# Moved transposes, two more homes for weight chunks, and chunks in halves, in a one-layer hybrid decoder step on eight cores

## The chip, the cores and the metric

The kernel runs on the eight cores of one Trainium2 chip, as one program; each core has its own part of the tokens and streams all the weights itself. The metric is the device time in microseconds (us) of the slowest core. A profile is one execution as the hardware profiler recorded it. PE is TensorE, DVE is VectorE, ACT is ScalarE, POOL is GpSimd and SP is SyncE, which here only issues DMAs.

## The reference

One layer of a decoder, for a prompt of 512 tokens and 8 single decode tokens, with width 2048, in f32:

```
h = rms_norm(x, norm_mix);  z = h @ w_in                      # 2048 x 7168
q_a, k_a, v_a, q_r, f_r, i_r, g_r = split(z)
o_att = attention of 8 heads: two softmaxes a head, q and k normed and roped,
        weights = softmax_1 - lam * softmax_2, decode tokens over a paged past of 256 keys
o_rnn = gated linear recurrence of 8 heads, state 128 x 128, decay sigmoid(f_r)
x = x + concat(norm(o_att), norm(o_rnn) * silu(g_r)) @ w_out   # 2048 x 2048
g = rms_norm(x) @ w_gate                                       # 2048 x 5632
x = x + (silu(causal_conv3(g)) * (rms_norm(x) @ w_up)) @ w_down
x = x + sigmoid(rms_norm(x) @ w_ple_gate) * (p @ w_ple_proj)
```

The outputs are x, the keys and values, the state of the recurrence and the last rows of the convolution.

## The kernel before, in words

**The stream.** 224 weight chunks pass through each core in a fixed order, c = 0 to 223: 0 to 55 of `w_in`, 56 to 71 of `w_out` (`C_OUT` = 56), 72 to 159 of gate and up (`C_FFN` = 72), 160 to 203 of down (`C_DOWN`), 204 to 223 of the last gate and its projection (`C_PLE`, the projection's four chunks are half as large). A full chunk is 128 x 4 x 512 f32, 1,048,576 bytes. SP issues its DMA (`weights`, L546) into a raw slot (`RAW_SLOTS`, `RAW_RING`: 13 slots in the long run; a slot comes free when the subtraction of the chunk before in it is done). ACT rounds the raw chunk to `w_hi` (`high`, L891), DVE subtracts it from the raw one to get `w_lo` (`low`, L1213), and PE multiplies both parts: a product of exact f32 is hi x hi + lo x hi + hi x lo. Two, later three, split slots hold the pairs; ACT waits for PE's use of the pair that was there.

**Two kinds of chunk.** In `w_in` a window chunk is multiplied with all 512 tokens of the core's window (48 matmuls, L766 and L767), an own chunk with the core's 68 rows only (12 matmuls, L749, L750 and L756). All chunks from `w_out` on are own chunks.

**Small tasks.** Transposes, scores, recurrence steps and so on (`small`: transposes at L579, scores at L615, past scores `ps` at L622) are put between two chunks by a table written by hand (`AFTER`, `put_after`): `sT` and `s5` turn the weights of the past, `kT` the keys, `khT` the decayed keys. They go through three scratch banks in rotation, so task n needs that the reader of task n - 3 (ACT's or DVE's copy) is done. On ACT and DVE the work of a chunk stands in a fixed order too: `empty` and `later` do the large pieces behind a chunk, and `small` reads the banks. `scratch_first` says in which of the chunks the banks are read before the next rounding. DVE makes the weights of the past (L1385 to L1388) at the chunks of `PAST_WEIGHTS_AT`.

```
def scratch_first(c):
    return c + 1 in WINDOW or c in HASTE
```

**Start and end.** PE runs 27 warm-up matmuls (L841) while the first chunk lands. The last chunk alone is rounded and subtracted in two halves, each awaited by itself.

Of the kernel before, what the change touches and what calls it, by code (L numbers as in the profile page):

```python
# [23 lines left out]
P = 128  # L24
D = 2048
# [78 lines left out]
def scratch_first(c):  # L104


    return c + 1 in WINDOW or c in HASTE


HASTE = [C_FFN - N_OUT + n + 1 for n in range(N_OUT)] + [C_DOWN + DOWN_CHUNKS * (n + 1) + (2 if n < N_OUT - 1 else 1) for n in range(N_OUT)]  # L110

# [14 lines left out]
RAW_SLOTS = [("kept", 0)] * 3 + [("decay", C_OUT - 1), ("fa", C_OUT), ("consts", C_OUT - 3), ("fb", C_OUT + 1)]  # L126
RAW_SLOTS += [(f"window {i}", C_OUT + 1 + 3 * i) for i in (1, 2, 3) for _ in range(2)]
RAW_FROM = [c for _, c in RAW_SLOTS]
RAW_WHERE = [where for where, _ in RAW_SLOTS]
# [3 lines left out]
def ring(first):  # L133

    out, last, uses = [], [None] * len(first), [0] * len(first)
    for c in range(C_END):
        s = min((s for s in range(len(first)) if first[s] <= c), key=lambda s: (-1 if last[s] is None else last[s], s))
        out.append((s, uses[s], last[s]))
        last[s], uses[s] = c, uses[s] + 1
    return out  # L140


RAW_RING, SPLIT_RING = ring(RAW_FROM), ring(SPLIT_FROM)

# [54 lines left out]
WARM = 27  # L199
# [98 lines left out]
def program(nc, a, o):  # L298
    ctx, mix_ctx, late_ctx, first_ctx, early_ctx, turned_ctx = [ExitStack() for _ in range(6)]
# [51 lines left out]
    kT = sb("kT", [P, HEADS, SEQ], F32, mix_ctx)  # L351
    gate_place = sb("gate_place", [P, 2 * KT * M], F32, mix_ctx)
    score = sb("score", [M, 2, SEQ], F32, mix_ctx)
    past = sb("past", [P, 2, PAST_KEYS], F32, mix_ctx)
# [39 lines left out]
    from_past = past[:, 1, 0:P]  # L394
    g_silu = gate_place[0:M, 0:HEADS * P]
    r_sq = past[0:M, :, :].rearrange("p a b -> p (a b)")[:, 0:HEADS * P]
    a_sq = past[0:M, 0, 0:COLS]
# [43 lines left out]
    turned_ctx.close()  # L441

# [67 lines left out]
    def _(sync):  # L510
        def weights(c):
# [8 lines left out]
            elif RAW_WHERE[s] == "fa":  # L520

                sync.wait_ge(b_full, task("or", NG - 1)[1])
            elif RAW_WHERE[s] == "decay":
# [30 lines left out]
        for c in range(C_END):  # L554
# [22 lines left out]
    def _(pe):  # L577
# [3 lines left out]
        def small(what, *i):  # L581
# [115 lines left out]
            elif what == "av":  # L697

                pe.wait_ge(*emptied("V", n, BANKS - 1))
                for j in range(GH):  # L700
                    pe.wait_ge(*read("wT", n * GH + j))
                    out, w = slice(j * P, (j + 1) * P), kT[:, n * GH + j, :]
# [38 lines left out]
        def rows_chunk(c, bank, hi, lo, first, last, at):  # L741

            (w_h, w_l), n = parts(c), row_tiles(c)
            for k in range(n):
                if c == C_END - 1 and k == 0:
                    pe.wait_ge(flag("last_half_hi"), 1)
                elif k == (n // 2 if c == C_END - 1 else 0):
                    pe.wait_ge(hi_ready, c + 1)
                pe.matmul(bank[0:M, :], hi[:, at + k, :], w_h[:, k, :], start=first and k == 0, stop=False)  # L749
                pe.matmul(bank[0:M, :], lo[:, at + k, :], w_h[:, k, :], start=False, stop=False)  # L750
            for k in range(n):
                if c == C_END - 1 and k == 0:
                    pe.wait_ge(flag("last_half_lo"), 1)
                elif k == (n // 2 if c == C_END - 1 else 0):
# [85 lines left out]
        for _ in range(WARM):  # L840
            pe.matmul(B[0][:, 0:P], all_ones, all_ones, start=True, stop=True)  # L841
# [36 lines left out]
    def _(act):  # L878
# [14 lines left out]
        def high(c):  # L893
# [11 lines left out]
            if c < C_END - 1:  # L905
                func(flat(parts(c)[0], c), flat(raw(c), c), ACT.Copy).then_inc(hi_ready, 1)
            else:
                h = CK * COLS // 2
                act.wait_ge(flag("last_half_in"), 16)
                func(flat(parts(c)[0], c)[:, 0:h], flat(raw(c), c)[:, 0:h], ACT.Copy).then_inc(flag("last_half_hi"), 1)  # L910
                act.wait_ge(landed[raw_at], 16 * (use + 1))
# [108 lines left out]

        def later(c):

# [778 lines left out]
```

## Time and profile before

| | us |
|---|---|
| median of 3 runs | 1015.26 |
| lowest and highest run | 1015.19, 1015.92 |
| the profiled execution, its own time | 1012.75 |
| its span on the slowest core (core 7) | 1011.0 |
| spans of all cores | 1004.5 to 1011.0 |
| PE busy on core 7 | 983.6 |
| DVE busy | 675.7 |
| ACT busy | 607.9 |
| POOL busy | 173.8 |

A span runs from the first to the last recorded instruction of a core, the time of a run has a little around it. Busy times overlap. A busy share is a mean over stages that differ, so that the rows are best read by stretches: the part up to some 500 us, where the chunks of `w_in` are multiplied, and the part behind it.

### The profile page before, as it was taken

The numbers are of one execution on the slowest core, as the hardware profiler recorded it, in microseconds if no ns is written. First come the engines' busy times: TensorE is split into PE (matmuls) and PEld (weight loads), VectorE is DVE, ScalarE is ACT, GpSimd is POOL, SyncE is SP. The second block draws the span as 40 slices with busy tenths as digits, with TensorE's granted clock in tenths as the row PEclk, the third lists the DMA queues.
The fourth block names the chain that finished last, engine by engine and source line by source line (L and its number), as shares of the span: only waits on it lengthen the run. The fifth ranks groups of instructions, "written<-read, shape, count | busy, mean of one in ns | idle before, by whom it ended". The sixth has DMA issues, their size and how long they took to land.

```text
span 1011.0 us, 11328 instructions; the slowest of 8 cores (1004.5 to 1011.0 us)
## 1 busy us (share of the span) xinstructions
PE 983.6 (97%) x4590; PEld 662.1 (65%) x4590; DVE 675.7 (67%) x604; ACT 607.9 (60%) x574; POOL 173.8 (17%) x141
## 2 busy tenths in 40 slices
PE   8999997999999999999999999999999999999987
PEld 7877776777777777777865566666666655555544
DVE  4847266468343583424259899988888777778877
ACT  4664473465332654315367888877888776666675
POOL 0100504110000000000110056666333320000000
PEclk9999998999999999999999999999999999999999
DMA  9636553344423334276889999999999999999993
GB/s 283 206 125 208 193 178 130 125 168 157 155 94 104 125 132 180 84 227 212 278 222 319 342 347 336 334 343 346 332 343 343 332 339 345 341 338 343 346 314 142
DMA packets 37547, 247.93 MB, mean 245 GB/s; under 512 B 5213, under 2 KB 5553, under 8 KB 9140
## 3 DMA queue, kind: packets, MB, share of 16 engines
q1 hardware_dynamic: 33928, 238.71, 69.8%
q0 software_dynamic: 3568, 8.51, 3.0%
q8 instruction: 36, 0.59, 0.2%
q14 instruction: 15, 0.12, 0.1%
HBM read 244.44 MB, written 2.81 MB: 245 GB/s over the span
## 4 chain that ended last, share of the span: by engine, by line
PE 69%; DMA 21%; ACT 4%; DVE 4%; issue 2%; SPq 0%; ACTq 0%; DVEq 0%
PE product L766 27%; PE product L756 9%; PE product L749 9%; PE product L750 9%; PE product L767 8%; DMA w_raw<-in_w_down 7%; DMA w_raw_window<-in_w_ple_gate 6%; DMA w_raw_window<-in_w_down 3%; DMA w_raw_window<-in_w_up 3%; ACT w_hi L891 3%; DVE w_lo L1213 3%; PE scratch L579 2%; DMA w_raw<-in_w_in 1%; PE scratch L615 1%; PE scratch L675 1%
## 5 line engine op out<-in xcount | busy, mean ns | idle before, releaser
L1213 DVE TENSOR_TENSOR w_lo<-w_raw,w_hi 128x2048 fp32r<-128x2048 f32 (+1 forms) x93 | 214.7, 2313 | 185.5 <-ACT w_hi L891 185.3
L891 ACT ACTIVATE w_hi<-w_raw 128x2048 fp32r<-128x2048 f32 (+1 forms) x96 | 177.6, 1851 | 161.4 <-PE product L766 85.8
L1213 DVE TENSOR_TENSOR w_lo<-w_raw_window,w_hi 128x2048 fp32r<-128x2048 f32 (+1 forms) x78 | 177.9, 2292 | 36.6 <-ACT w_hi L891 36.5
L891 ACT ACTIVATE w_hi<-w_raw_window 128x2048 fp32r<-128x2048 f32 (+1 forms) x79 | 146.1, 1860 | 47.6 <-DMA w_raw_window<-in_w_down 21.3
L749 PE MATMUL product<-w_hi,h2T_hi 128*68 128x512 f32 x416 | 164.7, 396 | 0.6 <-ACT w_hi L891 0.5
L750 PE MATMUL product<-w_hi,h2T_lo 128*68 128x512 f32 x416 | 163.9, 394 | 0.0
L766 PE MATMUL product<-w_hi,hT_hi 128*128 128x512 f32 x384 | 154.5, 402 | 3.2 <-ACT w_hi L891 3.2
L766 PE MATMUL product<-w_hi,hT_lo 128*128 128x512 f32 x384 | 152.1, 396 | 0.0
L756 PE MATMUL product<-w_lo,h2T_hi 128*68 128x512 f32 x416 | 113.5, 395 | 1.3 <-DVE w_lo L1213 1.3
L766 PE MATMUL product<-w_lo,hT_hi 128*128 128x512 f32 x384 | 93.5, 396 | 0.0
L766 PEld LDWEIGHTS product<-w_hi,hT_hi 128*128 128x128 f32 x384 | 72.9, 190 | 26.9 <-issue 6.4
L756 PEld LDWEIGHTS product<-w_lo,h2T_hi 128*68 128x68 f32 x416 | 56.6, 138 | 42.8 <-DVE w_lo L1213 6.0
L766 PEld LDWEIGHTS product<-w_hi,hT_lo 128*128 128x128 f32 x384 | 72.9, 190 | 16.7 <-issue 0.5
L766 PEld LDWEIGHTS product<-w_lo,hT_hi 128*128 128x128 f32 x384 | 72.5, 189 | 17.0
L749 PEld LDWEIGHTS product<-w_hi,h2T_hi 128*68 128x68 f32 x416 | 57.6, 138 | 38.6 <-ACT w_hi L891 1.6
L750 PEld LDWEIGHTS product<-w_hi,h2T_lo 128*68 128x68 f32 x416 | 57.5, 138 | 36.0
L749 PE MATMUL product<-w_hi,act_hi 128*68 128x512 f32 x176 | 69.6, 395 | 0.4 <-ACT w_hi L891 0.2
L750 PE MATMUL product<-w_hi,act_lo 128*68 128x512 f32 x176 | 69.3, 394 | 0.0
L756 PE MATMUL product<-w_lo,act_hi 128*68 128x512 f32 x176 | 49.7, 404 | 4.5 <-DVE w_lo L1213 4.0
L767 PE MATMUL product<-hT_hi,w_hi 128*128 128x512 f32 x128 | 52.7, 411 | 0.0
L767 PE MATMUL product<-hT_lo,w_hi 128*128 128x512 f32 x128 | 51.6, 403 | 0.0
L891 ACT ACT_TABLE_LOAD x34 | 43.6, 1283 | 7.8 <-PE scratch L594 6.5
(262 smaller groups left out, 1330.2 us busy)
## 6 DMA issues: line engine op xcount, KB each, us to landing
w_raw<-in_w_in SPq DMA_DIRECT2D x53, 1024.0 KB, 5.9
w_raw_window<-in_w_gate SPq DMA_DIRECT2D x21, 1024.0 KB, 21.8
w_raw_window<-in_w_up SPq DMA_DIRECT2D x21, 1024.0 KB, 21.9
w_raw_window<-in_w_down SPq DMA_DIRECT2D x19, 1024.0 KB, 33.9
w_raw<-in_w_up SPq DMA_DIRECT2D x11, 1024.0 KB, 22.7
w_raw<-in_w_down SPq DMA_DIRECT2D x11, 1024.0 KB, 33.5
w_raw<-in_w_gate SPq DMA_DIRECT2D x9, 1024.0 KB, 18.3
w_raw_window<-in_w_ple_gate SPq DMA_DIRECT2D x7, 1024.0 KB, 30.8
```

Source lines behind the costliest of these rows:

```text
L579: return pe.transpose(out, in_, ident[0:n, 0:n])
L615: mm = pe.matmul(bank[0:M, :], qT[half, n, :], kT[half, n, :], start=True, stop=True)
L675: mm = pe.matmul(bank[:, j * P:(j + 1) * P], khT[:, j, t, :], tok[:, t, j * P:(j + 1) * P], start=t == 0, stop=t == TILES - 1)
L749: pe.matmul(bank[0:M, :], hi[:, at + k, :], w_h[:, k, :], start=first and k == 0, stop=False)
L750: pe.matmul(bank[0:M, :], lo[:, at + k, :], w_h[:, k, :], start=False, stop=False)
L756: mm = pe.matmul(bank[0:M, :], hi[:, at + k, :], w_l[:, k, :], start=False, stop=last and k == n - 1)
L766: return pe.matmul(banks[b][:, :], x[:, part], ws[:, k, :], start=first, stop=stop)
L767: return pe.matmul(banks[b][:, :], ws[:, k, part], x, start=first, stop=stop)
L891: return nc.scalar.activation(out, in_, f, **kw)
L1213: dve.tensor_tensor(flat(lo, c)[:, h:], flat(raw(c), c)[:, h:], flat(hi, c)[:, h:].bitcast(F32), ALU.subtract).then_inc(lo_ready, 1)
```

## The change

Six edits go together.

1. 9 warm-up matmuls more, which PE issues when ACT's first part of the activations (`hT_hi`) is ready.
2. DVE makes the weights of the past one chunk later (`PAST_WEIGHTS_AT`, + 3 for + 2), behind the rope of the second key group; `sT` and `s5` move from chunk 18 to 22 (first group) and from 26 to 28 (second).
3. At two chunks (`EAGER`, 30 and 44) ACT reads the banks of `khT` ahead of the rounding and of the `tok` copies.
4. Raw slots get a chunk from which and one until which they are used. Two more pass through the list: `keys` (chunks 52 to 70) in the place of keys no longer used and `queries` (chunk 55). `x_mine` and `p_mine`, the core's own rows, are issued by POOL.
5. From `C_DOWN` on each full chunk is rounded in two halves, subtracted in two halves, and PE waits for each half.
6. The last norm's sum, logarithm and exponential stand at chunks `C_PLE`, `C_PLE` + 1 and `C_PLE` + 2, where all stood at `C_PLE` + 1.

```diff
 def scratch_first(c):
-    return c + 1 in WINDOW or c in HASTE
+    return c + 1 in WINDOW or c in HASTE or c in EAGER
+EAGER = [later_than("F", g, 4) - 1 for g in range(NG)]
+def in_halves(c):
+    return c >= C_DOWN and row_tiles(c) == CK
...
-RAW_SLOTS = [("kept", 0)] * 3 + [("decay", C_OUT - 1), ("fa", C_OUT), ("consts", C_OUT - 3), ("fb", C_OUT + 1)]
-RAW_SLOTS += [(f"window {i}", C_OUT + 1 + 3 * i) for i in (1, 2, 3) for _ in range(2)]
+RAW_SLOTS = [("kept", 0, C_END)] * 3 + [("decay", C_OUT, C_END), ("fa", C_OUT, C_END), ("consts", C_OUT - 2, C_END), ("fb", C_OUT + 1, C_END)]
+RAW_SLOTS += [(f"window {i}", C_OUT + 3 + 3 * i, C_END) for i in (1, 2, 3) for _ in range(2)]
+RAW_SLOTS += [("keys", C_OUT - 4, C_FFN - 1), ("queries", C_OUT - 1, C_OUT)]
...
-PAST_WEIGHTS_AT = [_c + 2 for _c in PAST_AT]
+PAST_WEIGHTS_AT = [_c + 3 for _c in PAST_AT]
...
-    put_after(later_than("K", 1, 2 + 4 * _g) - 1, ("sT", _g), ("s5", _g))
+    put_after(PAST_AT[_g] + 7 - 2 * _g, ("sT", _g), ("s5", _g))
...
-WARM = 27
+WARM = 27, 9
...
-            if c == C_OUT + 15:
-                sync.wait_ge(w_used, C_OUT)
-                sync.wait_ge(flag("rnn_mixed"), 1)
-                sync.wait_ge(b_full, task("ap", NG - 1)[1])
-                sync.dma_start(x_mine[:, :], a["x_mine"]).then_inc(flag("x_mine_in"), 16)
-                sync.dma_start(p_mine[:, :], a["p_mine"]).then_inc(flag("p_in"), 16)
...
-                if c == C_END - 1 and k == 0:
-                    pe.wait_ge(flag("last_half_hi"), 1)
-                elif k == (n // 2 if c == C_END - 1 else 0):
+                if in_halves(c) and k == 0:
+                    pe.wait_ge(flag("half_hi"), halves_until(c))
+                elif k == (n // 2 if in_halves(c) else 0):
                     pe.wait_ge(hi_ready, c + 1)
...
-        for _ in range(WARM):
-            pe.matmul(B[0][:, 0:P], all_ones, all_ones, start=True, stop=True)
+        for n in WARM:
+            for _ in range(n):
+                pe.matmul(B[0][:, 0:P], all_ones, all_ones, start=True, stop=True)
+            pe.wait_ge(flag("hT_hi_ready"), 1)
...
-            if c < C_END - 1:
+            if not in_halves(c):
                 func(flat(parts(c)[0], c), flat(raw(c), c), ACT.Copy).then_inc(hi_ready, 1)
             else:
                 h = CK * COLS // 2
...
+                func(flat(parts(c)[0], c)[:, 0:h], flat(raw(c), c)[:, 0:h], ACT.Copy).then_inc(flag("half_hi"), 1)
...
+                dve.wait_ge(flag("half_hi"), halves_until(c))
+                dve.tensor_tensor(flat(lo, c)[:, 0:h], flat(raw(c), c)[:, 0:h], flat(hi, c)[:, 0:h].bitcast(F32), ALU.subtract).then_inc(flag("half_lo"), 1)
...
+        pool.wait_ge(w_used, C_OUT)
+        pool.wait_ge(flag("rnn_mixed"), 1)
+        pool.wait_ge(b_full, task("av", NG - 1)[1])
+        pool.wait_ge(flag("att_sums"), NG)
+        pool.dma_start(x_mine[:, :], a["x_mine"]).then_inc(flag("x_mine_in"), 16)
+        pool.dma_start(p_mine[:, :], a["p_mine"]).then_inc(flag("p_in"), 16)
```

The first place is PE's order in the chunks of key group 1. Before, the past weights of group 0 are turned (into banks 2 and 0) behind window chunk 18, ahead of the own chunk 19:

```order
L767 MATMUL product3<-hT_hi,w_lo0 128x512 x4
L579 MATMUL scratch2<-const,past 128x128 [waits past_weights,scratch2_free]
L579 MATMUL scratch2<-const,past 128x128 x3
L579 MATMUL scratch0<-const,past 128x128 [waits scratch0_free]
L749 MATMUL product4<-w_hi1,hT_hi 68x512 [waits hi_ready]
L750 MATMUL product4<-w_hi1,hT_lo 68x512
```

In the change the same five transposes stand behind window chunk 22, ahead of the own chunk 23, in banks 0 and 1:

```order
L785 MATMUL product3<-hT_hi,w_lo0 128x512 x4
L597 MATMUL scratch0<-const,past 128x128 [waits past_weights,scratch0_free]
L597 MATMUL scratch0<-const,past 128x128 x3
L597 MATMUL scratch1<-const,past 128x128 [waits scratch1_free]
L767 MATMUL product4<-w_hi1,hT_hi 68x512 [waits hi_ready]
```

Behind the own chunk 23 the two `ps` tasks of group 1 follow in both, in banks 2 and 0, and behind them window chunk 24. In the change:

```order
L774 MATMUL product4<-w_lo1,hT_hi 68x512 [waits lo_ready]
L774 MATMUL product4<-w_lo1,hT_hi 68x512 x3
L640 MATMUL scratch2<-pages,qT 32x512 [waits k_pages_in,scratch0_free,scratch2_free]
L640 MATMUL scratch2<-pages,qT 32x512 x3
L640 MATMUL scratch0<-pages,qT 32x512 [waits k_pages_in,scratch0_free]
L640 MATMUL scratch0<-pages,qT 32x512 x3
L784 MATMUL product0<-w_hi0,hT_hi 128x512 [waits product0_free,hi_ready]
```

So bank 0, which the second `ps` task needs, is now the one that holds the turned past weights until ACT has copied them.

The second place is ACT's order at these chunks, with its copies of the turned past weights into `gate_place`. Before, they stand between the roundings of chunks 18 to 21:

```order
L891 ACTIVATE w_hi<-w_raw 128x2048 x2
L891 ACTIVATE gate_place<-scratch 128x512
L891 ACTIVATE gate_place<-scratch 128x8
L891 ACTIVATE kT<-scratch 128x512 x2
L891 ACTIVATE w_hi<-w_raw 128x2048 x2
```

In the change they stand behind the rounding of chunk 24, a table load and the eight sigmoids of a forget gate:

```order
L911 ACTIVATE w_hi<-w_raw 128x2048 x2
L911 ACT_TABLE_LOAD
L911 ACTIVATE fb<-fa 128x512
L911 ACTIVATE fa<-fa 128x512
...
L911 ACTIVATE fa<-fa 128x512
L911 ACTIVATE gate_place<-scratch 128x512
L911 ACTIVATE gate_place<-scratch 128x8
L911 ACTIVATE o_rnn<-product,stat 68x512
L911 ACTIVATE w_hi<-w_raw 128x2048 x2
```

So the copies have moved from the front of that stretch to its end, with only the `o_rnn` copy between them and the next rounding.

The third place is ACT's order at `khT` (`fa<-scratch`). Before, all its copies come behind the two roundings and the four `tok` copies:

```order
L891 ACTIVATE w_hi<-w_raw 128x2048 x2
L891 ACTIVATE tok<-product,stat 128x512 x4
L891 ACTIVATE fa<-scratch 128x512 x2
L891 ACTIVATE o_rnn<-product,stat 68x512
L891 ACTIVATE fa<-scratch 128x512 x2
```

In the change the first two stand ahead of the second rounding:

```order
L911 ACTIVATE w_hi<-w_raw 128x2048
L911 ACTIVATE fa<-scratch 128x512 x2
L911 ACTIVATE w_hi<-w_raw 128x2048
L911 ACTIVATE tok<-product,stat 128x512 x4
L911 ACTIVATE o_rnn<-product,stat 68x512
L911 ACTIVATE fa<-scratch 128x512 x2
```

So the banks of the first two `khT` are free by a rounding and four copies earlier.

The fourth place is SP's order behind `w_in`. Before, the two DMAs of the core's own rows stand between weight chunks:

```order
L546 DMA fa<-in_w_out 128x2048
L546 DMA fb<-in_w_out 128x2048
L567 DMA x_mine<-in_x_mine 68x2048
L568 DMA p_mine<-in_p_mine 68x256
L546 DMA w_raw<-in_w_out 128x2048
L546 DMA w_raw<-in_w_gate 128x2048
```

In the change SP issues weights alone there, two of which go into the new homes:

```order
L571 DMA w_raw_queries<-in_w_in 128x2048
L571 DMA w_raw_decay<-in_w_out 128x2048
L571 DMA fa<-in_w_out 128x2048
L571 DMA fb<-in_w_out 128x2048
L571 DMA w_raw<-in_w_out 128x2048 x2
L571 DMA w_raw_keys<-in_w_out 128x2048
L571 DMA w_raw_window<-in_w_out 128x2048 x2
```

So the two small transfers have left SP's queue, and the list of slots is longer by two up to chunk 70.

## Rows read from the trace of the kernel before

**Rows 1.** First line of the page.

```profile
span 1011.0 us, 11328 instructions; the slowest of 8 cores (1004.5 to 1011.0 us)
```

**Rows 2.** Windows, core 7: each engine's busy time (x count), granted clock, DMA share, GB/s.

```profile
350.00:375.00 25.00, 25.00 (x113) 19.04 (x113) 21.24 (x39) 16.66 (x12) 0.00 (x0) 1.00 0.38 127
...
875.00:900.00 25.00, 23.84 (x101) 12.51 (x100) 19.55 (x13) 15.95 (x10) 0.00 (x0) 1.00 0.99 342
```

**Rows 3.** Chain of waits, core 7: start us, us, what ended there.

```profile
167.71 13.15 PE product L767 x48
...
185.77 11.33 PE product L767 x48
...
958.42 33.59 DMA w_raw_window<-in_w_ple_gate
```

**Rows 4.** TensorE's timeline, core 7: start, us, what, [idle before <- releaser].

```profile
1.06 7.93 PE L841 MATMUL scratch<-own_decay 128*128 128x128 f32 x54 [1.06 <-DVE own_decay L1231]
11.66 0.80 PE L766 MATMUL product<-w_hi,hT_hi 128*128 128x512 f32 x1 [2.68 <-ACT w_hi L891]
```

**Rows 5.** Timeline of TensorE, core 0, first product.

```profile
10.00 0.50 PE L766 MATMUL product<-w_hi,hT_hi 128*128 128x512 f32 x1 [0.60 <-ACT w_hi L891]
```

**Rows 6.** Windows, core 7, at the start and at the keys.

```profile
12.00:16.00 4.00, 4.00 (x13) 3.12 (x13) 2.67 (x4) 3.13 (x6) 0.00 (x0) 0.66 1.01 418
...
150.00:175.00 25.00, 19.89 (x80) 15.29 (x80) 15.27 (x13) 10.24 (x11) 8.92 (x9) 0.86 0.36 124
```

**Rows 7.** Window at the keys, core 5.

```profile
145.00:170.00 25.00, 19.88 (x93) 14.86 (x92) 16.24 (x20) 12.53 (x16) 2.77 (x3) 1.00 0.25 90
```

**Rows 8.** Timeline, core 7, past weights and rope.

```profile
156.96 0.16 DVE L1385 RECIPROCAL stat<-stat 128x2 f32<-128x2 f32 x1
...
158.61 1.22 DVE L1295 TENSOR_TENSOR fb<-tok,rope_k 128x1024 f32<-128x1024 f32 x1
...
158.84 0.74 PE L579 MATMUL scratch<-const,past 128*128 128x128 f32 x5 [1.68 <-DVE past L1388]
...
159.50 0.67 ACT L891 ACTIVATE gate_place<-scratch 128x512 f32<-128x512 f32 x2 [0.34 <-PE scratch L579]
...
164.41 1.22 DVE L1300 TENSOR_TENSOR tok<-fa 128x1024 f32<-128x1024 f32 x1
...
165.78 1.94 PE L579 MATMUL scratch<-const,tok 128*128 128x128 f32 x8 [3.43 <-DVE tok L1300]
```

**Rows 9.** Timeline, core 7, at `ps` of group 1 and the sigmoids.

```profile
199.81 1.09 PE L622 MATMUL scratch<-pages,qT 64*32 64x512 f32 x16
...
200.42 0.63 ACT L891 ACTIVATE fb<-fa 128x512 f32<-128x512 f32 x1
...
200.82 0.50 PE L766 MATMUL product<-w_hi,hT_hi 128*128 128x512 f32 x1
...
204.60 0.67 ACT L891 ACTIVATE o_rnn<-product,stat 68x512 f32<-68x512 f32 x1
```

**Rows 10.** Timeline of TensorE, core 7, at the third `khT` of both groups.

```profile
264.06 0.65 PE L579 MATMUL scratch<-const,fb 128*128 128x128 f32 x4 [0.78 <-ACT fa L891]
...
392.14 0.66 PE L579 MATMUL scratch<-const,fb 128*128 128x128 f32 x4 [0.79 <-ACT fa L891]
```

**Rows 11.** Timeline, core 7, own rows on SP, and chunks 62 and 75.

```profile
516.18 0.33 SPq L567 DMA_DIRECT2D x_mine<-in_x_mine  x1
...
532.55 2.29 DVE L1213 TENSOR_TENSOR w_lo<-w_raw_consts,w_hi 128x2048 fp32r<-128x2048 f32 x1 [0.40 <-ACT w_hi L891]
...
534.87 0.33 SPq L546 DMA_DIRECT2D w_raw_consts<-in_w_gate  x1
```

**Rows 12.** Window, core 7, behind that issue.

```profile
535.00:540.00 5.00, 5.00 (x22) 3.00 (x23) 3.96 (x2) 3.87 (x3) 0.00 (x0) 1.00 0.70 264
```

**Rows 13.** ScalarE's roundings from window slots, core 7: count, minimum/median/maximum ns.

```profile
L891 ACT ACTIVATE w_hi<-w_raw_window x79: 1039/1917/1938, 519.1 to 1000.2; 128x2048 fp32r<-128x2048 f32 x74, 128x1024 fp32r<-128x1024 f32 x5
```

**Rows 14.** Timeline of VectorE, core 7, first half of the last chunk.

```profile
1001.59 1.22 DVE L1211 TENSOR_TENSOR w_lo<-w_raw_window,w_hi 128x1024 fp32r<-128x1024 f32 x1
```

More of the change, by code:

```diff
@@ L120, in row_tiles, with ring @@
     return PT if c >= C_PLE and (c - C_PLE) % PLE_CHUNKS == 0 else CK
-RAW_SLOTS = [("kept", 0)] * 3 + [("decay", C_OUT - 1), ("fa", C_OUT), ("consts", C_OUT - 3), ("fb", C_OUT + 1)]
-RAW_SLOTS += [(f"window {i}", C_OUT + 1 + 3 * i) for i in (1, 2, 3) for _ in range(2)]
-RAW_FROM = [c for _, c in RAW_SLOTS]
-RAW_WHERE = [where for where, _ in RAW_SLOTS]
+RAW_SLOTS = [("kept", 0, C_END)] * 3 + [("decay", C_OUT, C_END), ("fa", C_OUT, C_END), ("consts", C_OUT - 2, C_END), ("fb", C_OUT + 1, C_END)]
+RAW_SLOTS += [(f"window {i}", C_OUT + 3 + 3 * i, C_END) for i in (1, 2, 3) for _ in range(2)]
+RAW_SLOTS += [("keys", C_OUT - 4, C_FFN - 1), ("queries", C_OUT - 1, C_OUT)]
+RAW_FROM = [c for _, c, _ in RAW_SLOTS]
+RAW_WHERE = [where for where, _, _ in RAW_SLOTS]
 SPLIT_FROM = [0] * 2 + [C_OUT + 9]
-def ring(first):
+def ring(first, until):
     out, last, uses = [], [None] * len(first), [0] * len(first)
     for c in range(C_END):
-        s = min((s for s in range(len(first)) if first[s] <= c), key=lambda s: (-1 if last[s] is None else last[s], s))
+        s = min((s for s in range(len(first)) if first[s] <= c < until[s]), key=lambda s: (-1 if last[s] is None else last[s], s))
         out.append((s, uses[s], last[s]))
@@ L140, in ring @@
     return out
-RAW_RING, SPLIT_RING = ring(RAW_FROM), ring(SPLIT_FROM)
+RAW_RING, SPLIT_RING = ring(RAW_FROM, [c for _, _, c in RAW_SLOTS]), ring(SPLIT_FROM, [C_END] * len(SPLIT_FROM))
 SPLIT_AT = {}
@@ L298, in program @@
 def program(nc, a, o):
-    ctx, mix_ctx, late_ctx, first_ctx, early_ctx, turned_ctx = [ExitStack() for _ in range(6)]
+    ctx, mix_ctx, late_ctx, first_ctx, early_ctx, turned_ctx, keys_ctx = [ExitStack() for _ in range(7)]
     words = {}
@@ L519, in weights @@
                 sync.wait_ge(flag("state_out"), 16 * STATE_DMAS * NG)
-            elif RAW_WHERE[s] == "fa":
+            elif RAW_WHERE[s] in ("fa", "queries"):
                 sync.wait_ge(b_full, task("or", NG - 1)[1])
+            elif RAW_WHERE[s] == "keys":
+                sync.wait_ge(b_full, task("sw", HEADS - 1, 1)[1])
             elif RAW_WHERE[s] == "decay":
@@ L701, in small @@
                     pe.wait_ge(*read("wT", n * GH + j))
-                    out, w = slice(j * P, (j + 1) * P), kT[:, n * GH + j, :]
+                    out, w = slice(j * P, (j + 1) * P), wT[:, n * GH + j, :]
                     for t in range(TILES):
@@ L1081, in later @@
                 act.wait_ge(flag("ple_sum"), 1)
-                inverse_root(ST_OUT + 9, 1, D, M, "ple_root")
+                x = st(ST_OUT + 9, 1, M)
+                ple_log = step(func(x, x, ACT.Ln, scale=1.0 / D, bias=K("eps")[0:M, :]))
+            elif c == C_PLE + 2:
+                after(ple_log)
+                x = st(ST_OUT + 9, 1, M)
+                func(x, x, ACT.Exp, scale=-0.5).then_inc(flag("ple_root"), 1)
             if C_FFN + FFN_CHUNKS < c <= C_DOWN + 2:
@@ L1159, in small @@
                 bank, _ = full(what, *i)
+                if TURNS.index((what, *i)) == 0:
+                    act.wait_ge(lo_ready, C_OUT)
                 out = pT_hi[:, :, :] if what == "pT" else mixT_hi[:, n * CK:(n + 1) * CK, :]
```

43 lines of the change are left out of this document (27 added, 16 removed).

## The prediction

> **What bounds the kernel now.** I read the page first (span), then the windows of 25 us, then the chain of waits, and the timeline at each place that the diff touches. The profiled execution has a span of 1011.0 us [rows 1], its own time is 1012.75 us, so 1.75 us lie around the span; the median of the runs shown is 1015.26, 2.51 above this execution. I work the sum against 1012.75 and add it to the median.
>
> The windows show two kernels in one [rows 2]. Up to some 500 us TensorE is busy all the time while the DMA engines stand at 0.38: each window chunk costs 48 matmuls, 11.33 us in the chain [rows 3], and a TensorE stall of a microsecond there costs a microsecond. Late in the program DMA stands at 0.99 with 342 GB/s; a chunk of 1,048,576 bytes is then 3.07 us, and TensorE waits. The chain agrees: near the end it is made of weight transfers like the one of 33.59 us before the last gate chunks [rows 3]. Since a late stream that is full can't be caught up, what the first part loses or gains shifts the second part by as much; what makes ScalarE or VectorE quicker in the second part gains only behind the last transfer.
>
> **The change part by part.**
>
> *Warm matmuls.* The 27 warm matmuls (54 in the trace, two passes each) take 7.93 us on core 7 and end at 8.99; the first product starts at 11.66 after 2.68 us of idleness [rows 4]. Nine more, at 7.93 / 27 each, are 2.64 us and end about 11.6, so they fill the hole and delay nothing on this core. Then the clock: core 7 has 0.66 in 12 to 16 us [rows 6], so 0.34 x 4 = 1.3 us of work lost there. I take -1.3, with bounds -1.7 (the same with a little more lost after 16) and, where the first product starts early, as on core 0 at 10.00 after 0.60 us [rows 5], +2.0 us: 2.64 less 0.6. The slowest core decides, and it is a late one.
>
> *The past weights behind the rope.* Before, VectorE works on them from 156.96 to 158.61 and then on the rope of key group 1, which ends at 165.63; TensorE's transposes of the keys start at 165.78 after 3.43 us of idleness [rows 8]. With the past weights behind, the rope and the transposes come 1.65 us earlier: -1.6. The transposes of the past weights, for which TensorE waited 1.68 us, go elsewhere; but the rope still ends after the own chunk ahead of the keys: that chunk ran from 159.58 to 162.35 (165.78 - 3.43), now it can start at 158.84 - 1.68 = 157.16 and end at 159.9. So one hole of 4.2 us stays in place of two that were 5.1 together. The clock falls there now too: the 48 matmuls behind the transposes take 13.15 instead of 11.33 [rows 3], 1.8 lost. I leave that loss as it is (bounds 0 and -1.8).
>
> *Where the moved transposes stand.* This is the term on which the forecast hangs. The transposes of the past weights (0.74 us) now run just ahead of an own chunk (23) and the group of `ps` behind it. Three banks rotate, so the second `ps` task needs the bank from which ScalarE copies the turned past weights (`gate_place`). ScalarE's order puts that copy behind a table load and eight sigmoids of the next task in its queue, ahead of `o_rnn`. In the trace of before `ps` runs at 199.81 and the next window chunk starts at 200.82; the sigmoids begin at 200.42 and `o_rnn` stands at 204.60 [rows 9]. The copy takes `o_rnn`'s place, 204.60 + 0.67 (two such copies ran at 159.50 with that time [rows 8]) = 205.27. Then half of the `ps` group (0.5 us) and the semaphore's way (0.1), so the window chunk starts at 205.9 instead of 200.82: +5.1. The bounds are 0 (ScalarE ahead by as much) and +5.8 (both copies are waited for). Behind TensorE's idleness of some 4.6 us the clock may fall: 1.8 by the chain's row at the first hole [rows 3], and 0 by core 5, which kept 1.00 from 145 to 170 us [rows 7]. I take +1.5, near the chain's row, since that is of the slowest core; bounds 0 and 3.5 (core 7's 0.86 over the 25 us from 150 [rows 6] is 7.0 us at the half level, 3.5 lost).
>
> The Trainium skill (TensorE: Matmul & The Clock Gate, "HAM oscillation — how this bites in real kernels") says that a wait between batches of matmuls throttles the engine again, so that the next batch starts cold each time. By it the new stall would cost its clock loss for certain: 1.8 in place of 1.5, and the forecast would be 1017.1; by core 5's row alone it would be 0 and 1015.3. The two levels of 1.2 and 2.4 GHz are what a mean of 0.66 is mixed of.
>
> *The eager copies of the turned keys.* TensorE waits 0.78 us at 264.06 and 0.79 at 392.14 for ScalarE's copies behind four `tok` copies [rows 10]. The copies now come first: -1.6 (bounds -1.6 and 0, if the `tok` copies are then waited for instead).
>
> *New homes and x_mine.* Two more slots ("keys", "queries") let the stream run two chunks ahead before 500 us. But from chunk 75 the slot to be reused is that of chunk 62 in both orders; its subtraction ends at 534.84 and the transfer is issued at 534.87 [rows 11]. What has been fetched earlier has only been waiting: the DMA share of 535 to 540 is 0.70 [rows 12]. So 0, with -6.1 (two chunks of 3.07) if the lead survives. `x_mine` and `p_mine` were issued by SP at 516.18 [rows 11] ahead of a weight transfer; GpSimd now issues the same bytes when the queue has run out of slots. By the same hole it costs nothing; if it collides with the restarting stream it is its 557,056 + 69,632 bytes at 342 GB/s, +1.8.
>
> *Halves.* A half is rounded in 1.04 us instead of 1.92 for the whole [rows 13], so a chunk costs ScalarE 0.16 more; VectorE's half is 1.22 [rows 14] against 2.29 [rows 11], 0.15 more. That is hidden under 3.07 us of DMA a chunk. If it were not, the 59 full chunks that are newly halved would cost 59 x 0.15 = +8.9; but VectorE stands at 19.55 of 25 us there [rows 2], and 8 chunks add 1.2. Behind the last transfers the first subtraction can start 0.9 earlier (1.92 less 1.04), and two more chunks then cost 0.15 each: -0.6, bounds -0.9 and +0.5. The split of the sum, logarithm and exponential of the last norm over three chunks lies under DMA as well: 0.
>
> **The sum.** -1.3 - 1.6 + 5.1 + 1.5 - 1.6 + 0 - 0.6 = +1.5. That is 1014.25 for an execution like the profiled one, and 1016.8 for the median.
>
> **The rivals.**
>
> First, the lead of the homes survives. Against it stands the release of chunk 75's slot at 534.87 [rows 11], for it that DMA is the bound afterwards. Sum +1.5 - 6.1: 1010.7.
>
> Second, the new stall doesn't come, as ScalarE runs further ahead of TensorE than I read. For it, ScalarE is idle before the chunk; against it, the rounding ahead of the sigmoids waits for the same split slot as now. Without 5.1 and 1.5 the sum is -5.1: 1010.2.
>
> Third, on the other side, the clock after the new stall stays at its lower level as long as it did on core 7 around 165 us, where 3.5 us were lost [rows 6], instead of 1.5. It decides from a loss of 2.0 us on, since the sum then leaves the band. Sum +3.5: 1018.8. For it speaks that the new idleness is one piece of over 4 us, against it that core 5 showed none after the same wait.
>
> **How the numbers follow.** About 0.2% (2.0 us) is what a measurement of this kernel can tell from no change: 1013.2 to 1017.3. My own forecast has 0.42, the first rival 0.17, the second 0.10, the third 0.24, others 0.07 (the collision, VectorE too slow in halves, and gains that I overlooked). The forecast's own bounds lie near the band's upper edge, so a good tenth of the whole goes from it to slower. Faster 0.28 (both first rivals and a little), same 0.39, slower 0.33. The range reaches from the second rival to a bit past the third, 1009.5 to 1019.5; the likeliest case's own is 1014.5 to 1018.
>
> **What would show it.** A granted clock of 1.00 in 12 to 16 us on core 7, the first product still near 11.7: the warm matmuls. Transposes of the keys near 164.1. TensorE idle some 4.6 us ahead of the second `ps` task near 200 us, released by ScalarE's `gate_place` copy: the new stall. No idleness for `fa` at the turned keys. Chunk 75's transfer again the first after a gap in the stream, and `x_mine` landing inside it. DMA at 0.99 from 875 to 900 us with VectorE near 21 of 25, and the last product some 0.6 us closer to the last landing. If TensorE waits for DMA less than now late in the program, or `ps` is released at once, the prediction is wrong.

## The result

The changed kernel takes 1022.37 us (median of 4 runs, 1020.78 to 1024.65) where the kernel before takes 1015.59 beside it: the ratio is 1.0066, with an interval of 1.0045 to 1.0088. Two further samples, e5 and e14, on two chips, gave 1.0032 (1.0007 to 1.0057) and 1.0038 (1.0005 to 1.0071). So the change costs 3 to 7 us, by the intervals 0.7 to 9; 1016.8 was forecast, 1.5 more than before, with a range of 1009.5 to 1019.5. Medians below contain some disturbed executions of a program on eight cores, the ratios leave them out; compare kernels by ratios.

The profiled execution took 1020.78 us, with spans of 1011.7 to 1018.9 us. The start of core 7 (timeline of TensorE, columns as in [rows 4]):

```profile
1.06 8.45 PE L860 MATMUL scratch<-own_decay 128*128 128x128 f32 x54 [1.06 <-DVE own_decay L1263]
...
9.98 2.27 PE L860 MATMUL scratch<-own_decay 128*128 128x128 f32 x18 [0.47 <-ACT hT_hi L911]
...
12.85 0.47 PE L784 MATMUL product<-w_hi,hT_hi 128*128 128x512 f32 x1 [0.59 <-issue]
```

The further warm matmuls fill the hole of [rows 4]. They start at 9.98, when `hT_hi` is ready, and end at 12.25, not at the 11.6 of the forecast. The first product starts at 12.85 instead of 11.66, but not because of them: it waits for ScalarE's first rounding, which starts when the first part of a chunk has landed, and this came 1.14 us later in this execution (ScalarE, before and after):

```profile
10.98 0.63 ACT L891 ACTIVATE w_hi<-w_raw 128x512 fp32r<-128x512 f32 x1 [2.15 <-DMA w_raw<-in_w_in]
```

```profile
12.12 0.63 ACT L911 ACTIVATE w_hi<-w_raw 128x512 fp32r<-128x512 f32 x1 [2.19 <-DMA w_raw<-in_w_in]
```

The clock does what was expected. The windows of core 7, as in [rows 2, 6]:

```profile
12.00:16.00 4.00, 3.41 (x17) 2.69 (x16) 1.61 (x3) 3.76 (x7) 0.00 (x0) 1.00 1.02 346
...
875.00:900.00 25.00, 24.40 (x101) 11.80 (x100) 19.47 (x17) 16.61 (x19) 0.00 (x0) 1.00 1.00 339
```

It is 1.00 in 12 to 16 us where it was 0.66, and DMA is at 1.00 late in the program with 339 GB/s (342 in [rows 2]).

The place of the new stall, core 7, VectorE, TensorE and ScalarE in order of the place; the first two rows answer to [rows 8], the others to [rows 9]:

```profile
162.00 1.22 DVE L1332 TENSOR_TENSOR tok<-fa 128x1024 f32<-128x1024 f32 x1
...
163.37 1.94 PE L597 MATMUL scratch<-const,tok 128*128 128x128 f32 x8 [4.22 <-DVE tok L1332]
...
194.51 0.71 PE L597 MATMUL scratch<-const,past 128*128 128x128 f32 x5
...
197.93 1.06 PE L640 MATMUL scratch<-pages,qT 64*32 64x512 f32 x8
...
198.00 0.63 ACT L911 ACTIVATE fb<-fa 128x512 f32<-128x512 f32 x1
...
202.17 0.63 ACT L911 ACTIVATE gate_place<-scratch 128x512 f32<-128x512 f32 x2
...
202.80 1.21 PE L640 MATMUL scratch<-pages,qT 64*32 64x512 f32 x8 [3.80 <-ACT gate_place L911]
...
203.94 0.79 PE L784 MATMUL product<-w_hi,hT_hi 128*128 128x512 f32 x1
```

The rope ends at 163.22, and the transposes of the keys start 2.41 us earlier than in [rows 8] (0.75 of it was gained at the start). TensorE waits for them 4.22 us in one piece. Then the turned past weights (194.51) occupy the bank; the first `ps` task runs at 197.93, the second waits 3.80 us until ScalarE, behind the sigmoids, has made the `gate_place` copy, and the window chunk behind starts at 203.94 in place of 200.82. The wait is 3.80 us, not the forecast 4.6, and the second task then took 1.14 us where 0.6 was put in, so that the sum of 5.1 came out nearer than its parts.

The chain of waits of core 7 shows what followed (as [rows 3]):

```profile
165.31 13.16 PE product L785 x48
...
183.34 11.34 PE product L785 x48
...
202.26 0.49 ACT gate_place L911
...
204.00 12.70 PE product L784 x48
```

The products behind each wait, 13.16 and 12.70 us for 48 matmuls, are longer than the undisturbed 11.34. The granted clock there is 0.78 and 0.80:

```profile
165.00:175.00 10.00, 10.00 (x36) 7.98 (x35) 5.74 (x6) 2.48 (x3) 9.49 (x8) 0.78 0.58 195
205.00:210.00 5.00, 5.00 (x19) 4.03 (x18) 4.69 (x8) 0.17 (x1) 4.19 (x4) 0.80 0.43 79
```

At the turned keys nobody waits any more (as [rows 10], both without a wait), and SP's transfers show that the lead of the new homes is lost, as predicted; 537.06 is chunk 75, after a pause of 11 us:

```profile
267.20 1.03 PE L597 MATMUL scratch<-const,fb 128*128 128x128 f32 x8
...
394.11 1.03 PE L597 MATMUL scratch<-const,fb 128*128 128x128 f32 x8
```

```profile
521.40 4.48 SPq L571 DMA_DIRECT2D w_raw<-in_w_gate  x2
...
537.06 0.33 SPq L571 DMA_DIRECT2D w_raw_window<-in_w_gate  x1
```

**Where the time went.** For each core I took the start of a chunk's first product in the two timelines and subtracted before from after. The differences between successive places, in us:

| stretch | term | predicted | core 7 | mean of 8 cores |
|---|---|---|---|---|
| start to chunk 3 | warm matmuls, clock | -1.3 | -0.8 | -0.8 |
| chunk 18 to 20 | rope earlier, transposes gone | -1.6 | -1.7 | -1.5 |
| 20 to 23 | transposes' new place, clock at the keys | 0 | +0.5 | +0.9 |
| 23 to 24 | second `ps` waits | +5.1 | +5.1 | +5.5 |
| 24 to 25 | clock behind it | +1.5 | +1.4 | +1.7 |
| 30 to 46 | early copies of `khT` | -1.6 | -2.2 | -2.1 |
| 46 to 150 | homes | 0 | -0.1 | -0.3 |
| 150 to the end | halves | -0.6 | +5.7 | +4.0 |
| sum | | +1.5 | +7.9 | +7.4 |

Up to chunk 150 (some 785 us) the sum of the prediction, +2.1, and core 7, +2.2, agree; the mean of the cores is +3.4. Most of what was missed lies behind, where the stream sets the pace: in the two profiles this part took 4 us more, where 0.6 less was forecast. The time is that of the slowest core; the mean shows what a stretch cost, and is not the time itself.

### The profile page after: what moved, and what is told of

Same layout as the page of the kernel before. It is cut to its first block, busy times and chain, and to the rows that moved or that the text cites. A ratio compares the mean times of both kernels' runs of the same rounds, so it can differ in the third digit from the quotient of the medians.

```text
span 1018.9 us, 11485 instructions; the slowest of 8 cores (1011.7 to 1018.9 us)
## 1 busy us (share of the span) xinstructions
PE 988.3 (97%) x4608; PEld 659.4 (65%) x4608; DVE 682.7 (67%) x663; ACT 612.5 (60%) x633; POOL 182.9 (18%) x143
## 4 chain that ended last, share of the span: by engine, by line
PE 51%; DMA 24%; ACT 9%; POOL 8%; DVE 4%; issue 4%; SPq 0%; ACTq 0%; DVEq 0%
PE product L784 27%; DMA w_raw_window<-in_w_down 10%; PE product L785 8%; ACT w_hi L911 6%; DMA w_raw_window<-in_w_up 3%; PE product L774 3%; DMA w_raw<-in_w_ple_gate 3%; DMA w_raw_window<-in_w_ple_gate 3%; PE product L767 3%; PE product L768 3%; DMA w_raw_window<-in_w_gate 3%; DVE w_lo L1245 2%; POOL tap L1716 2%; POOL conv L1717 2%; POOL tap L1714 2%
## 5 line engine op out<-in xcount | busy, mean ns | idle before, releaser
L1245 DVE TENSOR_TENSOR w_lo<-w_raw,w_hi 128x2048 fp32r<-128x2048 f32 (+1 forms) x92 | 198.0, 2158 | 170.7 <-ACT w_hi L911 162.2
L911 ACT ACTIVATE w_hi<-w_raw 128x2048 fp32r<-128x2048 f32 (+2 forms) x109 | 176.8, 1636 | 149.4 <-PE product L784 59.2
L911 ACT ACTIVATE w_hi<-w_raw_window 128x1024 fp32r<-128x1024 f32 (+1 forms) x103 | 145.6, 1444 | 39.7 <-DMA w_raw_window<-in_w_down 19.9
L1245 DVE TENSOR_TENSOR w_lo<-w_raw_window,w_hi 128x2048 fp32r<-128x2048 f32 (+1 forms) x76 | 146.9, 1945 | 16.5 <-ACT w_hi L911 16.3
L767 PEld LDWEIGHTS product<-w_hi,act_hi 128*68 128x68 f32 x176 | 24.1, 137 | 38.0 <-ACT w_hi L911 21.9
```

The lines of the kernel that those rows point to most:

```text
L911: return nc.scalar.activation(out, in_, f, **kw)
L1245: dve.tensor_tensor(flat(lo, c)[:, h:], flat(raw(c), c)[:, h:], flat(hi, c)[:, h:].bitcast(F32), ALU.subtract).then_inc(lo_ready, 1)
```

## The experiments

Theories: **A**, the halves cost the late time. **B**, the new slots slow the stream. **C**, the stream's rate is a matter of the execution or the chip. **D**, the wait of the second `ps` task is the main cost and the late part follows it; **E**, the stream sets the end however early it starts. **F**, the homes as a whole slow the stream. Each kernel is timed against the kernel before on its own chip.

**e1**, the halves taken out of the change:

```diff
-    return c >= C_DOWN and row_tiles(c) == CK
+    return c == C_END - 1
```

> The change with only the last chunk in halves, as before; the five other edits stay. In the changed kernel core 7 was 2.19 us late at chunk 150 (785 us) and 7.9 us late at its end, and the DMA engines moved 335.2 GB/s from 560 to 960 us against 339.8 before. Theory A (the halves cost time in the DMA-bound part): the lag stays near 2 us from chunk 150 to the end, some 1017 to 1018 us. Theory B (the slots or the transfers of the new homes slow the stream, from 560 us on, so before any chunk is halved): the rate stays near 335 to 336 and the time near 1021 to 1023. Theory C (the rate differs from one execution to another): anything from 1016 to 1023, with a rate that goes along with the time.

Measured: 1024.19 us, ratio 1.0051 (1.0032 to 1.0071). Theory A falls: without the halves the loss is as large (a chunk of the late stream took 3.1398 us; the table at the end has all of these).

**e2**, the past weights of group 0 turned two chunks earlier:

```diff
-    put_after(PAST_AT[_g] + 7 - 2 * _g, ("sT", _g), ("s5", _g))
+    put_after(PAST_AT[_g] + 5, ("sT", _g), ("s5", _g))
```

> The change with the transposes of the past weights of group 0 behind chunk 20 instead of chunk 22, so that ScalarE's copy stands ahead of the sigmoids; nothing else. The wait of the second ps task (5.07 us on core 7, 5.1 to 5.9 on the others) should be gone and with it the 1.1 to 2.4 us lost at the lower clock behind it: every core 6 to 8 us earlier at chunk 26. Theory D (this wait is the main cost, and the late part follows it one to one): 6 to 8 us faster than the change, 1015 to 1016. Rival E (the late part is set by the stream alone, however early it starts): 2 us or less faster than the change.

Measured: 1016.94 us, ratio 0.9979 (0.9961 to 0.9997), on the chip on which e1 and e3, which keep the wait, took 1024.19 and 1023.63. The change itself was not timed on that chip. So one number in the table of tasks is worth some 7 us, and turns the change from slower to a little faster than before. Theory D holds, E falls: on the mean of the cores e2 begins chunk 150 6.2 us ahead of e1 and ends 6.4 us ahead. The timeline of TensorE, core 7:

```profile
179.45 0.66 PE L597 MATMUL scratch<-const,tok 128*128 128x128 f32 x4 [1.56 <-ACT gate_place L911]
...
198.15 1.09 PE L640 MATMUL scratch<-pages,qT 64*32 64x512 f32 x16
```

The `ps` group runs at 198.15 without a wait. A small new one, 1.56 us, stands at the keys, where four tasks now share three banks.

**e3**, the slots of before with the rest of the change:

```diff
-RAW_SLOTS += [("keys", C_OUT - 4, C_FFN - 1), ("queries", C_OUT - 1, C_OUT)]
...
+RAW_SLOTS += [(f"window {i}", C_OUT + 1 + 3 * i, C_END) for i in (1, 2, 3) for _ in range(2)]
```

> The change with the list of raw slots of before (no keys, no queries, the old chunks from which each slot is used); the buffers' new places and the issue of x_mine by GpSimd stay. Theory B (new slots slow the stream): the rate from 560 to 960 us goes back to 340 GB/s on all cores and the time to 1017 or 1018. Theories A and C: rate near 335 to 336 and 1021 to 1023.

Measured: 1023.63 us, ratio 1.0037 (1.0013 to 1.0061), and the rate (of the weight queue, mean of the eight cores) was 334.3 GB/s. It doesn't go back to 340, but that number is of another profile than this chip's. What decides is that e3 took 3.1362 us a chunk, like e1 and e2 (3.1398 and 3.1372), which have the new slots, and not like the kernel before on this chip (3.1265, e17): theory B falls.

**e4**, the kernel before with the halves alone (`in_halves` and the waits of the diff above).

> The kernel before with the halves alone. Theory A: the part from 808 us on becomes some 5 us longer, 1019 to 1021, with the cores' lag rising from chunk 160 on and nothing before. My prediction for this edit was -0.6 us: 1014 to 1016. Theory C: the rate of 560 to 800 us, ahead of the first halved chunk, differs from 339 GB/s as well.

Measured: 1016.53 us, ratio 0.9966 (0.9940 to 0.9992). By this ratio the halves gain 0.8 to 6.1 us, more than the 0.6 us that I gave them; by the medians it is 1.9 (1018.47 before). e13 below shows how little such an interval says by itself.

**e5**, the changed kernel unedited.

> The changed kernel itself, as a second sample beside the others of this call. If the rate of the weight stream is a matter of the execution (Theory C), the loss against the kernel before, timed on the same chip, is again 4.5 to 9 us while the rate from 560 to 960 us may be another than 336 GB/s.

Measured: 1022.61 us, ratio 1.0032 (1.0007 to 1.0057), rate 333.8 GB/s. The loss, 3.3 us (0.7 to 5.8), is under the expected 4.5 to 9, and the rate another, which theory C allows; the kernel before has no profile on this chip to tell the chip from the kernel.

**e6**, the kernel before with 9 more warm matmuls:

```diff
-WARM = 27
+WARM = 27, 9
...
-        for _ in range(WARM):
-            pe.matmul(B[0][:, 0:P], all_ones, all_ones, start=True, stop=True)
+        for n in WARM:
+            for _ in range(n):
+                pe.matmul(B[0][:, 0:P], all_ones, all_ones, start=True, stop=True)
+            pe.wait_ge(flag("hT_hi_ready"), 1)
```

> The kernel before with the 9 further warm matmuls alone. In four profiles with them the clock was 1.00 from 12 to 16 us on every core shown, in two without them 0.57 to 0.73 on most; but chunk 3 began at 47.6 us on the average over the cores with them, against 48.0 without. My prediction was -1.3 on a core that starts late and up to +2 on one that starts early. Forecast now: -0.4 on the average, so no difference in the time that can be measured (within 2 us). Rival: the late cores decide, -1.3 or more.

Measured: 1019.19 us, ratio 0.9999 (0.9986 to 1.0013). So no gain shows in the whole. The traces show two effects that work against each other. Where the first chunk lands early, the first product now waits for the matmuls. Core 4, TensorE, and ScalarE's first rounding:

```profile
1.06 10.48 PE L842 MATMUL scratch<-own_decay 128*128 128x128 f32 x72 [1.06 <-DVE own_decay L1233]
11.30 0.48 PE L766 MATMUL product<-w_hi,hT_hi 128*128 128x512 f32 x1
```

```profile
8.36 0.63 ACT L893 ACTIVATE w_hi<-w_raw 128x512 fp32r<-128x512 f32 x1 [1.82 <-DMA w_raw<-in_w_in]
```

The rounding ends at 8.99 and the product starts at 11.30, 2.3 us behind it. In the eight profiles without the nine matmuls the product starts 0.05 us behind that rounding on every core, in the twelve with them 0.2 to 0.9 us on the mean of the cores. The other effect is the clock: counted from the end of that rounding, chunk 3 begins 36.6 us later without them and 36.0 with them (means of these profiles), so 0.6 us are left of the 1.3 that were forecast.

**e7**, the kernel before with the move alone:

```diff
-PAST_WEIGHTS_AT = [_c + 2 for _c in PAST_AT]
+PAST_WEIGHTS_AT = [_c + 3 for _c in PAST_AT]
...
-    put_after(later_than("K", 1, 2 + 4 * _g) - 1, ("sT", _g), ("s5", _g))
+    put_after(PAST_AT[_g] + 7 - 2 * _g, ("sT", _g), ("s5", _g))
```

> The kernel before with the move of the past weights alone (made one chunk later by VectorE, turned behind chunks 22 and 28). By my prediction's terms -1.6 + 5.1 + 1.5 = +5.0. By what the changed kernel's profile shows for chunks 18 to 25 it is -1.7 and then 5.8 and 1.4 on the average of the cores, +5.5. Theory D: 5 to 7 us slower than before, so nearly all of the change's loss. Rival: under 3 us slower, so that the other edits cost the rest.

Measured: 1026.28 us, ratio 1.0061 (1.0031 to 1.0091), some 6 us (3.2 to 9.3), the whole of the change's loss and by the ratios more than the changed kernel loses on this chip (1.0032, e5), which has the early copies besides. Core 7, TensorE and ScalarE:

```profile
199.24 1.06 PE L622 MATMUL scratch<-pages,qT 64*32 64x512 f32 x8
...
203.48 0.63 ACT L891 ACTIVATE gate_place<-scratch 128x512 f32<-128x512 f32 x2
...
204.10 1.93 PE L622 MATMUL scratch<-pages,qT 64*32 64x512 f32 x8 [3.80 <-ACT gate_place L891]
```

It is the same wait of 3.80 us for the same copy.

**e8**, the change with all four `kT` of group 1 behind chunk 20 (read ahead of the next rounding), `sT` of group 0 behind 21 and `s5` behind 22:

```diff
-EAGER = [later_than("F", g, 4) - 1 for g in range(NG)]
+EAGER = [later_than("K", 1, 2) + 1] + [later_than("F", g, 4) - 1 for g in range(NG)]
...
-    put_after(PAST_AT[_g] + 7 - 2 * _g, ("sT", _g), ("s5", _g))
+    put_after(PAST_AT[_g] + 6 - _g, ("sT", _g))
+    put_after(PAST_AT[_g] + 7 - 2 * _g, ("s5", _g))
...
-    put_after(later_than("K", _g, 3 - _g), *[("kT", _g * GH + i) for i in range(GH // 2)])
+    put_after(later_than("K", _g, 3 - _g) + _g, *[("kT", _g * GH + i) for i in range(GH // 2)])
```

> The change with another order at the keys of group 1: all four kT behind chunk 20 (two were behind 19, where TensorE waited 4.4 us for the rope), copied ahead of the next rounding; the past weights of group 0 turned behind chunk 21, their last part (s5) behind 22. So both waits should be gone, that of 4.4 us with about 1.8 at the lower clock and that of 5.1 with 1.4: 12 us earlier at chunk 26 than the change on core 7, less 1 for waits among the four kT. If the late part follows one to one, 1009 to 1012 where the kernel before has 1015.5; if the stream sets the end by itself, 1014 or more.

Measured: 1009.3 us, ratio 0.9897 (0.9853 to 0.9940): faster than both kernels. TensorE's timeline, core 7, and its window from 150 to 175 us:

```profile
169.04 1.94 PE L598 MATMUL scratch<-const,tok 128*128 128x128 f32 x16
...
173.83 0.60 PE L598 MATMUL scratch<-const,past 128*128 128x128 f32 x4
...
189.71 1.09 PE L641 MATMUL scratch<-pages,qT 64*32 64x512 f32 x16
```

```profile
150.00:175.00 25.00, 25.00 (x123) 19.07 (x121) 18.15 (x14) 11.40 (x12) 12.09 (x11) 1.00 0.40 133
```

The 16 transposes of the keys run in one piece without a wait, since the rope is long done; `sT` and `ps` wait for nothing; TensorE is busy for all of the 25 us at a clock of 1.00, where [rows 6] have 19.89 and 0.86.

**e9 to e12**, on one chip: the kernel before; e8 without the halves; e8 with the slots of before (edits as in e1 and e3); e8 itself.

> The kernel before itself, once more with a profile. In the profile that the prediction stood on the stream moved 339.8 GB/s from 560 to 960 us; in the eight profiles since, of kernels with and without each edit, it moved 333.7 to 336.0. Theory C (that execution was a lucky one, and no edit slows the stream): 333 to 336 here, chunk 150 at 783 us on the average of the cores as in the first profile, and an end some 4 to 5 us later than 1011. Theory B' (the kernel before has a faster stream than the changed one): 339 to 340 again.

Measured: 1014.33 us, ratio to the kernel before 0.9999 (0.9978 to 1.0019). The rate was 337.6 GB/s, between the two theories' numbers: the profile that the prediction stood on had the fastest stream of all, and executions on different chips differ.

> The version with the keys turned later, with only the last chunk in halves. Theory A (halves cost time): faster than the version with the halves in the same call. My prediction's term (only the tail gains, 0.6): slower by 0 to 1 us. What the kernel before with halves alone showed (0.34% less): slower by about 3 us.

Measured: 1006.04 us, ratio 0.9904 (0.9882 to 0.9927).

> The version with the keys turned later, with the list of slots of before (no keys, no queries). My prediction's term for the new homes was 0, since the slot of chunk 62 sets chunk 75 in both: same time within 1.5 us. Rival: the lead of two chunks is worth up to 6.1 us, so this is slower by 3 us or more.

Measured: 1004.63 us, ratio 0.9914 (0.9885 to 0.9943).

> The version with the keys turned later, as the one to which the two kernels ahead are compared on the same chip. 1008 to 1011 again; chunk 150 at 773 us on the average of the cores.

Measured: 1004.56 us, ratio 0.9897 (0.9871 to 0.9922). That is below the expected 1008 to 1011, on a chip on which the kernel before has a median of 1014.81. Against it e10 is 1.5 us slower by the medians and the same by the ratios within their intervals; e11 is the same, so the new slots give nothing that shows, as the prediction had it.

**e13 and e14**, the kernel before and the changed one on one chip.

> The kernel before, on the same chip as the changed kernel of the next run. Theory C: the same rate from 560 to 960 us in both within 1 GB/s, chunk 150 at 782 to 783 us on the average of the cores, and 3 to 4 us between the two at the end as at chunk 150. Rival (the changed kernel's stream is slower by itself): 3 GB/s or more between them, and 6 to 7 us at the end.

Measured: ratio to itself 1.0061 (1.0007 to 1.0115); its median was 1031.51 us. The interval leaves out 1 for a kernel compared with itself, so a single ratio some 0.5% from 1 is weak evidence.

> The changed kernel on the same chip. Theory C: chunk 150 at 786 to 787 us on the average of the cores, the end 3 to 4 us later than the kernel before, ratio 1.003 to 1.005. Rival: a stream slower by 3 GB/s than the kernel before's, ratio 1.006 or more.

Measured: 1022.74 us, ratio 1.0038 (1.0005 to 1.0071). Windows of core 7 from 560 to 960 us, the last number GB/s, the kernel before first:

```profile
560.00:960.00 400.00, 392.29 (x1738) 226.70 (x1737) 334.12 (x184) 298.10 (x252) 120.69 (x77) 1.00 1.00 337
```

```profile
560.00:960.00 400.00, 389.26 (x1725) 221.05 (x1724) 335.41 (x229) 297.75 (x295) 133.59 (x77) 1.00 1.00 334
```

Chunk 150 begins at 783.2 and 787.2 us on the average of the cores, their spans lie 7.3 us apart on the average (1012.8 and 1020.1). So the rival of e14 is right on the stream: between the last 140 and the last 20 MiB a chunk took 3.1250 us before and 3.1465 in the change. The ratio of 1.0038 is the one that theory C gave (1.003 to 1.005), and the two slowest cores lie 5.3 us apart, not 7.3. So on the time the two are not told apart; of the stream theory C explains only the difference between chips.

**e15 to e18**, on one chip: the kernel before with the homes, the kernel before with e8's order, the kernel before, e8.

> The kernel before with the homes alone: new slots, buffers in their new places, x_mine and p_mine issued by GpSimd (and the last norm's three pieces at three chunks). My prediction's term was 0. Theory F (this edit slows the stream in its saturated part): 0.004 to 0.03 us more for a chunk between the last 140 and the last 20 MiB than e17, 1 to 4 us later in the end with chunk 150 at the same time. Rival: as e17 in both.

Measured: 1017.57 us, ratio 0.9961 (0.9915 to 1.0007), so no difference shown; 3.1312 us for a chunk.

> The kernel before with the mended order alone: four kT behind chunk 20, past weights of group 0 turned behind 21 and s5 behind 22, the early copies of khT; no homes, no halves, no further warm matmuls. Chunk 150 at 773 to 774 us on the average of the cores, as in e8, since that came from the order. If the homes slow the stream, this has e17's pace and beats e18; if not, it is within 2 us of e18, slower by the halves' gain.

Measured: 1009.5 us, ratio 0.9892 (0.9844 to 0.9940); 3.1306 us for a chunk; chunk 150 at 774.9 us.

> The kernel before, for its pace on this chip: 3.09 to 3.13 us for a chunk between the last 140 and the last 20 MiB, chunk 150 at 782 to 784 us.

Measured: 1018.21 us, a single run; 3.1265 us for a chunk.

> The version with the keys turned later and all the other edits, for its pace on this chip. Theory F: a pace as e15's, above that of e16 and e17. Rival (the pace goes with the order, or with nothing): as e16's.

Measured: 1008.6 us, ratio 0.9880 (0.9826 to 0.9934); 3.1438 us for a chunk.

The order alone (e16) has nearly all of the gain. With the homes alone and with the order alone a chunk takes 0.004 to 0.005 us more, which single profiles can't tell from nothing, and with all together 0.017. So theory F doesn't hold in its simple form: no single edit carries it.

## Why the prediction was wrong

**Right in place and size.** The wait of the second `ps` task (5.1 forecast, 5.07 on core 7 and 5.5 on the mean), found in the order of ScalarE's rows; the clock behind it (1.5; 1.4 and 1.7, with a granted clock of 0.80 on core 7 from 205 to 210 us); the rope (-1.6; -1.7); the new homes (0; e11), whose lead ended at chunk 75 as read from [rows 11]. The early copies gave 2.1 to 2.2 instead of 1.6. All eight cores lost 1.0 to 2.5 us to the clock behind the new stall, so core 5 of [rows 7], which kept 1.00 behind a wait of 3.4 us, was no guide. By the rule of the Trainium skill, TensorE: Matmul & The Clock Gate, "HAM oscillation — how this bites in real kernels", each core was to lose; the trace agrees at the new stall, and not on core 5 at the wait before.

**Mis-sized.** The warm matmuls: -1.3 forecast, by core 7's clock; the kernel before with them alone showed 0.9999, and the profiles by the clock some 0.6 us less (e6). Here the step "the slowest core decides, and it is a late one" failed: when the first chunk lands changes from one execution to the next (on core 0 its rounding ended at 9.95 us in the first profile and at 12.35 in the changed kernel's), and core 0 went from first to second last. Of the mean -0.8 at chunk 3 in the table, 0.2 is earlier landing alone. The move, sized -1.6 + 5.1 + 1.5 = +5.0, cost 6.2 us alone (e7); 5.0 lies inside the interval, so this size stands.

The halves: -0.6 forecast. The timed runs don't settle their size (-3.5 by e4's ratio, interval -6.1 to -0.8; e10 against e12 no measurable difference), but the traces do: from the last landing of a weight chunk to the end of the span it is 11.1 to 11.6 us on the mean of the cores in the ten profiles without the halves and 10.1 to 10.8 in the ten with them, 0.85 less on the average. Their mechanism is in the chain of the changed kernel, where a subtraction starts 1.09 us behind its rounding's start instead of behind the 1.92 us of a whole rounding [rows 13]:

```profile
990.85 1.07 ACT w_hi L911
...
991.94 1.22 DVE w_lo L1243
```

**The step that failed** is "what the first part loses or gains shifts the second part by as much". The shift itself holds, as e2 against e1 shows; what doesn't hold is that the second part keeps its length otherwise. The sum had only the halves' -0.6 there, and put a slower stream at nothing. From chunk 150 to the end the change took 4.0 us more in the first pair of profiles and 3.3 more on the chip of e13 and e14. In the first pair 3.9 of it lie between the last 140 and the last 20 MiB of the stream. A smaller miss lies in the first part: +3.4 on the mean of the cores (+4.0 in e14 against e13) where +2.1 was forecast.

How much of this reaches the time is not settled. The ratios of the two further samples are 3.3 and 3.9 us, no more than the lag at chunk 150, and with the order of e8 the late part ran from 2.4 us shorter (e11 against e9) to 2.3 longer (e18 against e17).

On four chips and in the first pair, whose chips are not known, a chunk of the saturated stream took longer in every kernel that has most of the change's edits than in those with at most one, or with the order alone (e16):

| chip | before, before with one edit, or with e8's order (us a chunk) | the change, or most of it |
|---|---|---|
| first pair | 3.0885 | 3.1207 |
| e1 to e4, e15 to e18 | 3.1265, e4 3.1280, e15 3.1312, e16 3.1306 | e1 3.1398, e2 3.1372, e3 3.1362, e18 3.1438 |
| e5 to e8 | e6 3.1320, e7 3.1236 | e5 3.1419, e8 3.1426 |
| e9 to e12 | 3.1079 | e10 3.1115, e11 3.1099, e12 3.1127 |
| e13, e14 | 3.1250 | 3.1465 |

(Time between the landing of the last 140 and the last 20 MiB of the weight queue, by 120, mean of the cores.) Over some 120 chunks that is 0.2 to 3.9 us. Each number is one execution, so a small difference says little; what speaks for a real one is that the order is the same in all five rows. It is not the halves (e1 and e10 lack them), not the slots (e3, e11), not the move or the warm matmuls alone (e7, e6), and not other transfers: the queues besides that of the weights moved 0.35 MB a core in this stretch in all twenty profiles. What it is stays open. One thing goes along with it in three of the five rows: where the cores run closer together, the stream is slower. The cores' starts of chunk 100 spread with a standard deviation of 1.58, 1.31 and 1.46 us in before, e13 and e7, and of 1.20, 0.68 and 0.68 in the change, e14 and e5; but e18 (1.26) and e3 (1.34) against e17 (1.29), and e16 with 0.85 and a pace near e17's, don't fit. It wasn't tried by an experiment.

That the profile before came from a quick execution (1012.75 against a median of 1015.26) with the fastest stream of all hid this further: it was taken as the stream's pace. From chunk 150 to the end it took 224.6 us, where the three later profiles of the same kernel (e9, e13, e17) took 228.7 to 229.6.

## What to carry to other kernels

When a small task is moved, follow the rotation of its scratch banks to the next task that needs the same bank, and look where on the reading engine the copy that frees it stands: eight sigmoids ahead of it cost 5 us and a clock drop, and placing the tasks anew, with the early copies of `khT` (e16), gained some 9 us by the medians and 11 by the ratio. Read where each core stands at a chunk in the middle and take the mean over the cores; the slowest core of one execution is no constant of the kernel. And don't take one execution's pace for the stream's.

## What was not expected of the hardware

The stream's rate differs from chip to chip, not by kernel alone: the kernel before took 3.1079, 3.1250 and 3.1265 us for a chunk on the chips of e9, e13 and e17, and 3.0885 in the first profile. That is 1.2%, some 4.6 us over 120 chunks, as much as the change costs. Each is one execution, but the kernel's median goes the same way where it was timed beside: 1014.81 us on the chip of e9 and 1018.53 on that of e17. Compare only on the same chip.
